# First weights, ramp and attention of an encoder block reordered on VectorE and ScalarE, with a third head turn moved and transposes placed inside products

## What was changed

- First weights. The third chunk (g1) is loaded and split in halves, its first half between the input tiles, and TensorE multiplies it by the first four input tiles ahead of tiles 4 to 7 of g0 and u0. The squares of the input and their sums are spread between the splits.
- Ramp. The last scaling of a silu tile goes from GpSimd to VectorE. VectorE splits d2 and d3 and makes the last hidden tile ahead of the first operand splits (`xo_rest`), and the splits for the first block products stand in a new order. ScalarE defers two splits of b2.
- Last down products of the first block: four, not three, of their first halves are taken ahead.
- Attention. The gate projection gb is cut in two, `gbx` ahead of the latent products, `gb` in its old place; their weights are repacked, the same bytes in all. The key norm's square root and reciprocal become Ln, Exp and Square on ScalarE and two operations on VectorE. The scores' multiply and maximum become one operation, then a negation of 128 values. Scores, turns, values and outputs stand in a new order; the third head's turn is ahead of the neighbourhood's.
- The transpose of the first half of `merged` is put before the last of the `ba` products, that of `h2` before the last two of the `out` products.
- ScalarE's function tables are loaded by explicit preloads.

```diff
-    pieces += [(f"nv.{k}", PIECE, "nv") for k in range(DK // 2)]
+    pieces += [(f"nv.{k}", PIECE, "nv") for k in range(2)]
+    pieces += [(f"gbx.{k}", PIECE, "gbx") for k in range(DK // 2)]
+    pieces += [(f"nv.{k}", PIECE, "nv") for k in range(2, DK // 2)]
     pieces += [(f"uq.{k}", HEADS * QK, "uq") for k in range(QL)]
     pieces += [("uk", PIECE, "uk3"), ("uv", PIECE, "uv2")]
-    pieces += [(f"gb.{k}", PIECE, "gb") for k in range(DK)]
+    pieces += [(f"gb.{k}", PIECE, "gb") for k in range(DK // 2)]
...
                 elif m == 3:
+                    load_half_of(2, 0)
                     load_half_of(0, 1)
                     load_half_of(1, 1)
-            for c in range(2, len(FIRST_SPLITS)):
+            load_half_of(2, 1)
+            for c in range(3, len(FIRST_SPLITS)):
                 load(c)
...
-            for k, n in [(0, "g0"), (1, "g0"), (0, "u0"), (1, "u0")] + [(k, n) for k in range(2, DK) for n in ("g0", "u0")]:
+            half = DK // 2
+            for k, n in ([(0, "g0"), (1, "g0"), (0, "u0"), (1, "u0")] + [(k, n) for k in range(2, half) for n in ("g0", "u0")]
+                         + [(k, "g1") for k in range(half)] + [(k, n) for k in range(half, DK) for n in ("g0", "u0")]):
...
-                for m in range(DK):
-                    if m < 3:
-                        pe.wait_ge(h_added, downs_added(j, 0))
-                        quarters(m, False)
+                pe.wait_ge(h_added, downs_added(j, 0))
+                for m in range(4):
+                    if m == 3:
+                        pe.wait_ge(last_sums, product(j, "b") + 1)
+                    quarters(m, False)
...
+            def gate_half(job_name):
+
+                p = begin(job_name)
+                pe.wait_ge(ev("xg_own"), 1)
+                for k in range(DK):
+                    arrived(pe, f"{job_name}.{k // 2}")
+                    c = SPLIT * (k % 2)
+                    mm = halves(f"{job_name}.{k // 2}", p, k, QUARTER, xg_own[:, k, :],
+                                ((c, c + QUARTER), (c + QUARTER, c + SPLIT)), k == 0, k == DK - 1)
+                    if k % 2:
+                        end(mm)
...
+            gate_half("gbx")
             latent("lat0")
...
             values_up(0)
+            key_sums(3)
...
-            key_sums(3)
             scores(0)
             scores(1)
-            pe.wait_ge(ev("xg_own"), 1)
-            own_projection("gb", SPLIT)
-
+            gate_half("gb")
+            scores(2)
             turn_probs(0)
-            scores(2)
+            values_up(1)
             turn_probs(1)
-            values_up(1)
+            scores(3)
             values_up(2)
+            turn_probs(2)
...
-            scores(3)
             outputs(0)
-            turn_probs(2)
+            outputs(1)
+            turn_probs(3)
...
+            merge_rows("baa", range(PAIRS), 0, steps=False)
+            merge_rows("bac", range(PAIRS - 1), 1)
             pe.wait_ge(ev("merged_ready"), 1)
             turn_split("tm0", merged, (0, 1))
+            merge_rows("ba", range(PAIRS - 1, PAIRS), 1)
...
-            output_rows("out", (4, 5, 6, 7), (1,))
-
+            output_rows("oud", (4, 5), (1,))
             pe.wait_ge(ev("h2_ready"), 1)
             turn_split("tX0", h2, (0, 1))
+            output_rows("out", (6, 7), (1,))
...
+                own.after(nc.scalar.activation(key_y[:], rk_m[:, n, :], ACT.Ln, scale=1.0 / QK))
+                own.after(nc.scalar.activation(key_y[:], key_y[:], ACT.Exp, scale=-0.5))
+                nc.scalar.activation(key_ysq[:], key_y[:], square).then_inc(ev("key_root_ready"), 1)
...
             split_lo("d0")
             split_lo("d1")
+            last_silu()
+            split_lo("d2")
+            plain_hid(3)
+            split_lo("d3")
+            hidden_lo(1, True)
             xo_rest(0)
+            add_down(PLAIN - 1, 0)
             xo_rest(2)
-            tt(na_gain[:], gain[:, G_NAQ:G_NAQ + 1], gain[:, G_NAK:G_NAK + 1], mul)
-            plain_hid(3)
-            split_lo("d2")
-            hidden_lo(1, True)
-            split_lo("d3")
+            add_down(PLAIN - 1, 1)
             xo_rest(5)
-            add_down(PLAIN - 1, 0)
             xo_rest(1)
-            add_down(PLAIN - 1, 1)
+            add_down(PLAIN - 1, 2)
             sum_weights(PLAIN, "a")
-            xo_rest(4)
-            add_down(PLAIN - 1, 2)
+            add_down(PLAIN - 1, 3)
             split_lo(f"a{PLAIN}.p0")
-            add_down(PLAIN - 1, 3)
-            xo_rest(6)
             add_down(PLAIN - 1, 4)
...
-                eng.wait_ge(ev("key_rms_ready"), n + 1)
-                own.after(recip(rk_m[:, n, :], rk_m[:, n, :]))
+
+                eng.wait_ge(ev("key_root_ready"), n + 1)
+                own.after(stt(rk_m[:, n, :], rk_m[:, n, :], -0.5 / QK, key_ysq[:], mul, mul))
+                stt(rk_m[:, n, :], rk_m[:, n, :], 1.5, key_y[:], add, mul).then_inc(ev("key_rstd_ready"), 1)
...
-                frees(tt(two(prob[:, n % 2, :]), pair(JOB_PAIR[f"S{n}"]), two(rk_m[:, n, :]), mul), f"S{n}")
+                largest = neg_max[:, PAIRS + n:PAIRS + n + 1]
+                frees(nc.vector.tensor_tensor_reduce(two(prob[:, n % 2, :]), pair(JOB_PAIR[f"S{n}"]), two(rk_m[:, n, :]),
+                                                     1.0, NEG, mul, ALU.max, largest), f"S{n}")
...
-            for i in range(2 * PLAIN):
+            for i in range(2 * PLAIN - 1):
                 scaled_silu(i)
```

More of the change, by code:

```diff
@@ L62 @@
 PT_LAST = T - 4 * P
+SIGMOIDS, ROOTS = "sigmoid_and_others", "sqrt_and_others"
+LOGS_EXPONENTS, SILUS = "natural_log_exp_and_others", "silu_and_others"
 WARM_UP = 16
@@ L96 @@
 DOWN_AFTER = (0, "b", 1, 2, 3, "a", 5, 6)
-LAST_DOWN_PAIRS = (3, 0, 1, 3, 2, 1, 3, 2)
+LAST_DOWN_PAIRS = (3, 0, 1, 2, 3, 1, 2, 3)
 UP_ORDER = (0, 1, 4, 5, 2, 3, 6, 7)
@@ L138, in piece_list @@
     pieces += [(f"nk.{n}", PIECE, "nk") for n in range(PAIRS)]
-    pieces += [(f"nv.{k}", PIECE, "nv") for k in range(DK // 2)]
+    pieces += [(f"nv.{k}", PIECE, "nv") for k in range(2)]
+    pieces += [(f"gbx.{k}", PIECE, "gbx") for k in range(DK // 2)]
+    pieces += [(f"nv.{k}", PIECE, "nv") for k in range(2, DK // 2)]
     pieces += [(f"uq.{k}", HEADS * QK, "uq") for k in range(QL)]
     pieces += [("uk", PIECE, "uk3"), ("uv", PIECE, "uv2")]
-    pieces += [(f"gb.{k}", PIECE, "gb") for k in range(DK)]
+    pieces += [(f"gb.{k}", PIECE, "gb") for k in range(DK // 2)]
     pieces += [(f"bb.{k}", PIECE, "bb") for k in range(PAIRS)]
-    pieces += [(f"ba.{k}", PIECE, "ba") for k in range(PAIRS)]
-    pieces += [(f"out.{k}", PIECE, ("outa", "outb", "out", "out")[k // 2]) for k in range(DK)]
+    pieces += [(f"ba.{k}", PIECE, "bac" if k < 3 else "ba") for k in range(PAIRS)]
+    pieces += [(f"out.{k}", PIECE, ("outa", "outb", "oud", "out")[k // 2]) for k in range(DK)]
     for names in (("G0", "U0", "G1", "U1", "D0"), ("G2", "U2", "D1"), ("D2",)):
@@ L344, in build @@
         k_sq = mid.new("k_sq", [P, 2, T])
+        key_y = at("key_y", hid_at + 4 * PIECE, [P, T])
+        key_ysq = at("key_ysq", hid_at + 4 * PIECE + TILE, [P, T])
         mixer = Region(h_at, DK * TILE)
@@ L376, in build @@
         gate_a = at("gate_a", gate_at, [P, SPLIT])
[L377 to L378 removed]
+        gate_b = at("gate_b", silu_at + 4 * 4 * HALF, [P, SPLIT])
+        merged_b = at("merged_b", hid_hi_at + 12 * SPLIT, [P, SPLIT])
         h2_sq = merged_b
@@ L381, in build @@
         na_PT = at("na_PT", na_PT_at, [P, 2, PAIRS, P])
-        assert gate_at + 12 * SPLIT <= silu_at and 8 * PAIRS * P <= 4 * 4 * HALF and place[0] <= nc.sbuf_usable_end
+        assert 4 * SPLIT <= TILE and 8 * PAIRS * P <= 4 * 4 * HALF and place[0] <= nc.sbuf_usable_end
         last_up, last_down = f"b{DUOS - 1}.3", f"d{DUOS - 1}.7"
@@ L441, in build @@
         load_x = [sem(f"load_x{m}") for m in range(DK)]
-        load_half = [sem(f"load_first_half{c}") for c in range(2)]
+        load_half = [sem(f"load_first_half{c}") for c in range(3)]
         load_gain, load_mat, load_c = sem("load_gain"), sem("load_mat"), sem("load_c")
@@ L568, in first_number @@
         def first_number(c, part):
-            return 2 * part + c + 1
+            return 3 * part + c + 1
         def split_hi(name):
@@ L629, in key_split_hi, with key_hi_done, key_split @@
             job(eng, hi_place[name][1])
-            copy(key_hi[name][:], slot(name)[:]).then_inc(ev(f"{name}_hi_done"), 1)
+            copy(key_hi[name][:], slot(name)[:]).then_inc(key_hi_done(name)[0], 1)
+        def key_hi_done(name):
+            return (ev("uv_hi_done"), 1) if name == "uv" else (ev("key_hi_done"), KEY_HI_ORDER.index(name) + 1)
+        def key_split(name):
+            c = KEY_PIECES.index(name)
+            return (ev("lat_w_split"), c + 1) if c < KL else (ev("key_w_split"), c - KL + 1)
         def key_split_lo(eng, name):
-            eng.wait_ge(ev(f"{name}_hi_done"), 1)
+            eng.wait_ge(*key_hi_done(name))
```

(156 more changed lines are left out.)

36 lines of the change are left out of this document (15 added, 21 removed), and 4 rows, old and new, of the table late.

## The program it belongs to

```python
h = h + 0.5 * swiglu(rmsnorm(h, g1), w_gate1, w_up1, w_down1)     # 528 x 1024, d_ff 2816
xn = rmsnorm(h, mix_norm)
c_q, c_kv, k_r, q_na, k_na, v_na, g_a, g_b = split(xn @ w_in)
o_a = mla_mixer(c_q, c_kv, k_r)       # latent attention, 8 heads, keys rms-normed by head, softmax over 528
o_b = na_mixer(q_na, k_na, v_na)      # neighbourhood attention, 8 heads, 16 x 8 window + 16 meta tokens
merged = sigmoid(g_a) * (o_a @ w_a) + sigmoid(g_b) * (o_b @ w_b)
h = h + merged @ w_out
h = h + 0.5 * swiglu(rmsnorm(h, g2), w_gate2, w_up2, w_down2)
return h[:, 16:]
```

## Baseline

| | us |
|---|---|
| median of 3 runs | 571.53 (571.12 to 571.72) |
| the profiled execution's own time | 569.39 |
| its span, slowest core | 567.6 |
| spans of the 8 cores | 562.0 to 567.6 |
| TensorE busy | 546.9 (96%) |
| VectorE busy | 392.8 (69%) |
| ScalarE busy | 211.6 (37%) |
| GpSimd busy | 42.2 (7%) |
| moved by DMA | 101.99 MB, mean 180 GB/s |

### Its profile

The page is one execution under the profiler, slowest core; times in us unless marked ns, Lnnn a source line. Parts: engine busy times, 40 slices in busy tenths (PEclk is TensorE's granted clock), DMA queues, the critical chain, the costliest instruction groups (busy, mean ns, idle before and its releaser), DMA issues. The chain is left out here.

```text
span 567.6 us, 9722 instructions; the slowest of 8 cores (562.0 to 567.6 us)
## 1 busy us (share of the span) xinstructions
PE 546.9 (96%) x4087; PEld 467.7 (82%) x4087; DVE 392.8 (69%) x491; ACT 211.6 (37%) x298; POOL 42.2 (7%) x25
## 2 busy tenths in 40 slices
PE   7999899999999999999999999999999999999985
PEld 7999899999999999999999999985987846533320
DVE  3899897897988889797988886572866895200000
ACT  4737323442433444142433432053723656030000
POOL 0021300000000000000000000051183200000000
PEclk9999899999999999999999999999999999999999
DMA  7992105412314241322414141399997869999995
GB/s 198 339 311 100 38 1 158 148 65 76 133 54 149 75 150 52 131 79 74 123 65 144 66 130 37 127 287 328 297 336 275 250 216 331 342 332 318 336 329 186
DMA packets 31211, 101.99 MB, mean 180 GB/s; under 512 B 3648, under 2 KB 5184, under 8 KB 31168
## 3 DMA queue, kind: packets, MB, share of 16 engines
q1 hardware_dynamic: 30624, 100.84, 54.5%
q10 hardware_dynamic: 544, 0.54, 0.4%
HBM read 100.56 MB, written 0.26 MB: 178 GB/s over the span
## 5 line engine op out<-in xcount | busy, mean ns | idle before, releaser
L648 PE MATMUL ps<-xo_hi,slot_lo 128*128 128x264 f32 x288 | 81.6, 283 | 0.0
L1660 DVE SCALAR_TENSOR_TENSOR h<-ps,h 128x528 f32<-128x528 f32 x80 | 56.2, 702 | 26.7 <-PE ps L815 17.4
L648 PE MATMUL ps<-xo_hi,w_op_b 128*128 128x264 f32 x252 | 71.6, 284 | 1.0 <-DVE hid L1711 0.6
L648 PE MATMUL ps<-xo_lo,w_op_b 128*128 128x264 f32 x252 | 71.8, 285 | 0.0
L648 PE MATMUL ps<-xo_lo,w_op_a 128*128 128x264 f32 x252 | 71.6, 284 | 0.0
L648 PE MATMUL ps<-xo_hi,w_op_a 128*128 128x264 f32 x252 | 71.4, 283 | 0.2 <-DVE silu L1711 0.2
L648 PEld LDWEIGHTS ps<-xo_hi,slot_lo 128*128 128x128 f32 x288 | 54.2, 188 | 0.0
L1316 ACT ACTIVATE hid_hi<-hid 128x528 fp32r<-128x528 f32 x22 | 14.2, 646 | 105.7 <-DVE hid L1727 99.9
L815 PE MATMUL ps<-hid_lo,down_hi 128*128 128x264 f32 x256 | 51.9, 284 | 0.0
L815 PE MATMUL ps<-hid_hi,slot_lo 128*128 128x264 f32 x256 | 51.9, 284 | 0.0
L815 PE MATMUL ps<-hid_hi,down_hi 128*128 128x264 f32 x256 | 51.6, 283 | 0.0
(11 more groups left out here) (311 smaller groups left out, 1185.1 us busy)
## 6 DMA issues: line engine op xcount, KB each, us to landing
slot<-weights SPq DMA_DIRECT2D x162, 512.0 KB, 12.1
slot<-weights SPq DMA_DIRECT2D x19, 384.0 KB, 15.7
slot<-weights SPq DMA_DIRECT2D x8, 448.0 KB, 4.0
h<-xT SPq DMA_DIRECT2D x8, 264.0 KB, 7.8
slot<-weights SPq DMA_DIRECT2D x5, 256.0 KB, 8.6
m_k<-rot ACTq DMA_DIRECT2D x2, 264.0 KB, 9.7
na_bias<-bias SPq DMA_DIRECT2D x1, 416.0 KB, 12.8
out<-merged SPq DMA_DIRECT2D x1, 256.0 KB, 2.0
```

The costliest lines, as they stand in the source:

```text
L648: mm = nc.tensor.matmul(dst, x, y, start=first and n == 0, stop=last and n == 2)
L1660: stt(two(h[:, m, :]), banks(b), 0.5, two(h[:, m, :]), mul, add).then_inc(h_added, 1)
```

## A guess before measuring

The prediction took TensorE to bound the kernel, and the weights in the last 20 us. Its terms, 0.8 + 3.4 + 2.6 = 6.8 us, took 571.5 to 564.7 us, range 561.0 to 568.5.

## Measured

The kernel now needs 2.4% less time.

| | before | after |
|---|---|---|
| median us | 571.33 | 557.34 (556.84 to 557.68) |
| ratio after / before | | 0.9759, 95% interval 0.9746 to 0.9773 |
| profiled execution, its span | 569.39, 567.6 | 556.84, 555.0 |
| spans of the 8 cores | 562.0 to 567.6 | 553.1 to 555.0 |
| TensorE busy | 546.9 | 543.3 (98%) |

The account below looks back on a forecast made before the run.

Parts of the forecast that it names:

- the start: Kernel start: 0.8 us of the 1.4 us that half of g1 fills in waits for the input's splits.
- the ramp: Ramp: 3.4 us gained of up to 4.8; VectorE stays nearly full, so part comes back as later waits.
- attention and tail: Attention to kernel end: 2.6 us in all, from the shorter key norm and fewer waits for weights at the end.
- early gate half: Attention: half of the gate's weights, used ahead, lets loads run further ahead; part of 5.3 us of end waits goes.
- one window of 4 us at a DMA share of 0.46: At 458 to 462 us: DMA works at a share of 0.46 because slots are held.
- the 5.3 us of waits at the end: Last 20 us, where weights bound the kernel: TensorE's waits for DMA, of which part goes.
- way to the other side: Early gate half asks for weights while DMA is full, VectorE's backlog gives back the ramp's 3.4 us: 574 us; slower 0.06.
- shorter key norm: Attention: removes the 0.9 us wait for a key sum; the faster VectorE chain is otherwise hidden behind TensorE.
- Transposes inside products: Attention and tail: they gain mostly time that the stream takes back; no size of their own.
- 3.2 us of waits: Ramp: TensorE waits 2.4 us for the split of d3 and 0.8 us for an addition.
- 1.6 us of lower clock: Ramp, behind these waits: granted clock of 0.50 and 0.68 in two windows of 2 us costs 1.6 us.
- The premise: Whole kernel: TensorE, busy 546.9 of 567.6 us, bounds it; new orders win only from 20.7 us idle and lower clock.

## Review

### Why the prediction was too small

The prediction said that the time falls from 571.5 to 564.7 us, by 0.8 us at the start, 3.4 in the ramp and 2.6 in attention and tail. The measured time is 557.34 us; the ratio 0.9759 (0.9746 to 0.9773) is 13.8 us. The direction was right, and so was the idea that an early gate half lets the weights run ahead. The sizes were not, and of the ramp's account a step failed too. Sizes below come from differences of ratios; the kernel after was measured with its own before only, so they take it that its ratio holds on the other chips. Where the traces give another size, it stands beside.

**The main cause.** Two limits lie close together at the end of this kernel, TensorE's own work and the stream of weights, and the change moved both. TensorE reached the second feed-forward block at 496.2 us before and at 486.5 after (medians of the 8 cores), and the stream kept pace. Ramp and gate split alone, added to the kernel before, gave 9.9 of the 13.8 us (ratio 0.9826, 0.9809 to 0.9843). The stream moved because it starts earlier, as the first block ends 6.4 us sooner, and because it pauses less. Its pauses between 430 and 470 us, while keys and values are computed, fell from 8.9 to 1.4 us by the DMA shares (medians of the cores). About half of this fall came from the gate projection's split: half of its weights are used, and their slots come free, ahead of the latent products. With the gate put back in one piece and all else kept, the pauses were 5.3 us and the ratio 0.9844 (0.9823 to 0.9865), 4.9 us more than after; the slowest core's span grew by 2.2 us, from 555.0 to 557.2. TensorE reached the second feed-forward block at 486.0 us in that kernel, no later than in after, and took 70.1 us from there in place of 67.5, waiting on the slowest core 5.0 us for weights in place of 3.4. So what the split is worth is the stream's, not TensorE's chain. The other half of the fall goes with the rest of the change, which also opens two more places for weights in the attention stage; that these places matter was not tried.

In windows of 10 us between 470 and 540 us, at DMA shares of 0.99 to 1.02, the stream of the slowest cores moved 296 to 344 GB/s before and after. The Trainium skill, page "DMA: Bandwidth & Descriptors", section "Specifications", gives about 358 GB/s as what HBM allows one core. The trace agrees: no such window goes above it, and one of 360 GB/s, at 430 to 440 us with ramp and gate split alone, lies at it. But a full share is not yet the full rate, and pauses are not all that can be gained.

**The term that failed: attention and tail, 2.6 us.** The prediction named the mechanism (the early gate half lets the loads run ahead), but sized it by one window of 4 us at a DMA share of 0.46 and by the 5.3 us of waits at the end. The pauses had to be added up over the whole attention stage: four windows of 10 us at 0.69, 0.82, 0.70 and 0.89 hold 9.0 us on the slowest core of before. The gate split alone was worth 4.9 us where it was taken away, and all that is left of the 13.8 us beside the start and the ramp is about 10 us. For some 5 of these no run names one part: the undoings of ramp, gate split, attention and transposes, one at a time, cost 3.4, 4.9, 0.5 and -0.3 us (the last two within the noise), 8.5 in all. That fits two limits of which one covers what the other loses, and is argued, not shown. The prediction's way to the other side did not come about: no core of after waits for weights between 360 and 480 us.

**Attention's own chain.** The prediction said that the shorter key norm removes a wait of 0.9 us and that the rest of the faster chain is hidden. The wait is gone. With key norm and order of attention put back the ratio was 0.9767 (0.9749 to 0.9784) beside 0.9759: no measurable difference. But TensorE then needed 119.8 us, not 115.8, from the first projection to the second feed-forward block; the 4.0 us came out of waits for weights, which fell from 2.0 to 3.5 us a core to at most 0.6. So this part is worth nothing by itself only because the slack at the end just covers it.

Where ramp and gate split alone were added to the kernel before, no wait for weights was left, and 3.9 us of the 13.8 were missing. They cannot be put down to attention's chain: the kernel with everything but the new attention had 3.4 of them (0.9767 beside 0.9826). In the traces TensorE reached the second feed-forward block at 490.0 us with these other parts and at 492.1 without them, 1.0 us of it by an earlier start of attention and 0.8 within it, the size of the transposes; the median core ended 0.9 us earlier. Which of first weights, last down products, transposes, table loads and the further place for weights brings how much was not tried, nor whether attention's chain, added in their place, would bring as much.

**Transposes inside products.** The prediction gave them nothing of weight. With both outside again the ratio was 0.9754 (0.9739 to 0.9769), no measurable difference: right, since the stream takes back their 0.9 us.

**The ramp, 3.4 us.** With the ramp alone undone the ratio was 0.9819 (0.9803 to 0.9836), 3.4 us over after, which is the size forecast; by the traces the slowest core ended 2.5 us later. The reasoning behind it was still wrong, so the match is luck. It started from 3.2 us of waits and 1.6 us of lower clock and let part come back as later waits of TensorE for VectorE. Nothing came back in TensorE's time: from the first down product to the first block product it needed 22.4 us before and 17.7 after (4.7 less), and from there to attention another 1.8 us less (297.1 and 295.3). What eats part of it is the stream at the end: with the ramp undone TensorE came to the second feed-forward block 3.5 us later and made up over 1 us of it by shorter waits for weights. With the ramp's order undone it needed 20.5 us for the first stretch, not 22.4, and its granted clock stayed at 1.00 from 66 to 70 us, behind a wait of 1.4 us, where in the slowest core of before it fell to 0.50 behind one of 2.4. The 0.8 us of the second wait, which the prediction set before the fall too, came some 5 us after the clock was back. Which other part of the change shortened these waits was not tried.

**The start, 0.8 us.** The first down product started at 57.9 us before and 57.6 after (medians of the cores, which lie up to 2 us apart). Four further kernels with the new start had it at 56.9 to 57.5 us, one more with the old start at 57.7, so it brought some 0.1 to 1 us. These traces cannot tell 0.8 from 0.3.

**The premise.** The prediction held that new orders can win only the 20.7 us in which TensorE idled, and a lower clock. Idle time fell by 20.7 - 11.7 = 9.0 us, the span by 12.6; the other 3.6 us lay in busy time. The lower clock is some 1.7 of them, an estimate from 3.4 us at 0.50 on the slowest core. Short waits do not show as idle time either, since the modelled ends of matmuls cover them. The latent product of before shows one: its groups of two follow each other at 0.24 to 0.25 us, and then one starts 0.43 us after the last.

```profile
416.06 0.41 PE L655 MATMUL ps<-xg_lo,lat_hi 128*128 128x264 f32 x2
416.30 0.41 PE L655 MATMUL ps<-xg_hi,slot_lo 128*128 128x264 f32 x2
416.73 0.51 PE L655 MATMUL ps<-xg_hi,lat_hi 128*128 128x264 f32 x2
417.07 0.41 PE L655 MATMUL ps<-xg_lo,lat_hi 128*128 128x264 f32 x2
```

From there to the start of the query product (uq) the two kernels differ as these lines show, before and after; the latent product started at 410.75 and 407.40 us:

```profile
418.45 1.83 PE L913 MATMUL ps<-slot,cq_T 128*64 128x384 f32 x10 [0.72 <-DVE cq_T L1903]
```

```profile
413.44 2.16 PE L934 MATMUL ps<-slot,cq_T 128*64 128x384 f32 x12
```

That is 7.70 us before and 6.04 after, so 1.66 us of waits are filled by the gate's early half, of which only 0.72 us was listed as a wait. With the gate put back in one piece the stretch took 7.70 us again.

### What to carry to other kernels

Where weights stream through slots to the end, add up the missing DMA share over the whole stretch from the stream's start, not one window, and look for work that can use and free its slots ahead of the pause. Then read both limits: how far TensorE's waits for data at the end are the slack that hides a slower chain. With two limits so close, parts taken away one at a time cost less than they gave together (8.5 of 13.8 us here), so a part that measures nothing alone need not be idle, and what is missing between two kernels belongs to no part until a kernel with that part alone is run. A wait count understates what an order costs, so compare the time from one milestone to the next as well.

### What the runs showed of the hardware

- One chip granted all cores a clock of 0.92 to 0.95 on average for the whole kernel: before took 586.74 us there, and 569.57 to 571.33 us on the chips where the cores were granted 0.99 to 1.00. With the gate split alone it was 0.44% slower at that clock, with TensorE the limit up to the end; what the gate split alone does at full clock no run tells.
- The fall of the granted clock in the ramp of before came on six of the eight cores, to 0.50 for 3.4 us on each. It came behind the first of two waits, of 2.2 to 2.4 us on these six. Cores 5 and 7 waited 2.0 and 2.4 us at the same place and kept 1.00 from 66 to 72 us. From the first down product to the first block product these two needed 21.1 and 21.4 us, the other six 22.3 to 22.7. With the ramp of before in the kernel after, that wait was 1.4 to 1.6 us and no core's clock fell.
- A load of ScalarE's function table took 1.28 us, and the next activation began at once (load at 457.91 us, activation at 459.20 us, in before):

```profile
457.91 1.28 ACT L1512 ACT_TABLE_LOAD   x1
459.20 0.74 ACT L1512 ACTIVATE prob<-prob,neg_max 128x528 f32<-128x528 f32 x1
```

The Trainium skill, page "ScalarE: Activation LUTs", section "What ACT_TABLE_LOAD costs", gives about 1283 ns for the load and about 1380 ns more for a drain, at every switch to another set. The load agrees; a drain of that length stands neither between these two rows nor ahead of the load, as the activation before it ended at 457.89 us.
